# The last attention product of a hybrid decoder layer, moved from behind product unit 7 to behind unit 3

### Which function is being tuned?

```python
gates = jax.nn.sigmoid(gate_logits.reshape(bsz, s_len, N_BRANCH, D_MODEL))
branches = (out_a, out_b, out_c, out_d)
merged = gates[:, :, 0, :] * (branches[0] @ w_branch[0])
for i in range(1, N_BRANCH):
    merged = merged + gates[:, :, i, :] * (branches[i] @ w_branch[i])
x = x + rms_norm(merged @ w_out, g_post_mix)
```

```python
s = (jnp.einsum('bqhn,bkhn->bhqk', qn, k_nope, preferred_element_type=F32)
     + jnp.einsum('bqhr,bkr->bhqk', qr, k_rope, preferred_element_type=F32)) * scale
s = jnp.where(kpos[None, :] <= qpos[:, None], s, -jnp.inf)
p = jax.nn.softmax(s, axis=-1).astype(v.dtype)
return jnp.einsum('bhqk,bkhd->bqhd', p, v)
```

### Which lines change?

Three things are reordered; no instruction is added or removed. On TensorE the attention product of pair 3 stands behind unit 3 instead of unit 7. On ScalarE its rounding stands ahead of the split of chunk C_OUT instead of behind it. On VectorE its low part stands behind the gating of unit 3, ahead of the two halves of chunk C_OUT, instead of behind the gating of unit 7. Semaphores and their counts stay as they are.

```diff
--- before.py
+++ after.py
@@ -297,7 +297,7 @@
         TAIL = 3
         SCORES_AFTER = (13, 17, 21, 25)
         VALUES_AFTER = (17, 21, 25)
-        LAST_VALUES_AFTER = 7
+        LAST_VALUES_AFTER = 3
         BLOCKS = [(a, b) for a in range(4) for b in range(4)]
         FIRST_ORDER = [(g, t) for g in range(2) for t in range(T)]
         PROJ_ORDER = [(g, t) for t in range(T) for g in range(2)]
@@ -758,9 +758,9 @@
                         side_step(l, s)
                         split(l, s + 3)
 
-                split(l, C_OUT)
                 act.wait_ge(attn_psum, nth(l, 4, 3))
                 branch_hi(l, 3, psum[:, 2, :])
+                split(l, C_OUT)
                 split(l, C_OUT + 1)
                 split_half(l, C_OUT + 2, 0)
                 merged_hi(l, 0)
@@ -1220,12 +1220,12 @@
                 pair_transpose(l, 3, BLOCKS[13:])
                 gate_unit(l, 2)
                 gate_unit(l, 3)
+                branch_lo(l, 3, ORDER_D, psum[:, 2, :])
                 split_half(l, C_OUT, 0)
                 gate_unit(l, 4)
                 split_half(l, C_OUT, 1)
                 for n in range(5, 8):
                     gate_unit(l, n)
-                branch_lo(l, 3, ORDER_D, psum[:, 2, :])
                 split_half(l, C_OUT + 1, 0)
                 gate_unit(l, 8)
                 split_half(l, C_OUT + 1, 1)
```

### What does the profiler show before the change?

One profiled execution on the slowest core, in us unless ns is written; L12 is line 12 of the kernel. 1 busy time (PEld: TensorE's weight loads), 2 busy tenths in 40 slices (PEclk: granted clock), 3 DMA queues, 4 the chain that ended last, 5 costly groups with the idle time before them and its releaser, 6 DMA issues.

```text
span 790.4 us, 11023 instructions
## 1 busy us (share of the span) xinstructions
PE 779.2 (99%) x4005; PEld 653.8 (83%) x4005; DVE 542.3 (69%) x794; ACT 413.7 (52%) x647; POOL 63.2 (8%) x86
## 2 busy tenths in 40 slices
PE   9999999999999999999999999999999999999997
PEld 6898788877888888888889988888678888888885
DVE  5677776789777566655666867766988756565663
ACT  7566665543475445444546574655336745444441
POOL 1210000006110000000020000000233000000000
PEclk9999999999999999999999999999999999999999
DMA  9696555544466656667826856555544666557631
GB/s 314 175 291 209 178 168 163 187 159 127 143 207 216 204 181 186 189 195 215 279 67 197 283 161 187 182 164 162 158 155 136 203 222 188 187 186 206 178 120 54
DMA packets 88201, 145.87 MB, mean 185 GB/s; under 512 B 10316, under 2 KB 51556, under 8 KB 88164
## 3 DMA queue, kind: packets, MB, share of 16 engines
q1 hardware_dynamic: 88020, 145.24, 58.8%
q10 hardware_dynamic: 144, 0.13, 0.0%
HBM read 144.31 MB, written 1.05 MB: 184 GB/s over the span
## 4 chain that ended last, share of the span: by engine, by line
PE 94%; DVE 4%; ACT 1%; issue 1%; POOL 0%; POOLq 0%; DVEq 0%
PE banks L1393 23%; PE banks L1395 23%; PE banks L1394 23%; PE banks L1441 11%; PE banks L1442 5%; PE banks L1445 2%; DVE w_lo L871 1%; DVE probsT L993 1%; PE banks L1613 1%; PE banks L1444 1%; PE banks L1496 1%; PE banks L1405 1%; PE banks L1481 1%; PE banks L1451 1%; DVE rows L1139 1%; ACT w_hi L532 1%
## 5 line engine op out<-in xcount | busy, mean ns | idle before, releaser
L871 DVE TENSOR_TENSOR w_lo<-raw,w_hi 128x1024 fp32r<-128x1024 f32 (+1 forms) x256 | 304.8, 1220 | 113.0 <-ACT w_hi L532 112.3
L532 ACT CAST w_hi<-raw 128x1024 fp32r<-128x1024 f32 (+1 forms) x256 | 257.4, 1043 | 105.7 <-PE banks L1445 46.1
L1393 PE MATMUL banks<-w_hi,xT_both 128*128 128x512 f32 (+2 forms) x472 | 181.9, 385 | 0.5 <-DVE w_lo L871 0.5
L1395 PE MATMUL banks<-w_hi,xT_both 128*128 128x512 f32 (+2 forms) x472 | 178.4, 378 | 0.0
L1394 PE MATMUL banks<-w_lo,xT_both 128*128 128x512 f32 (+2 forms) x472 | 178.4, 378 | 0.0
L1441 PE MATMUL banks<-xT_both,w_hi 128*128 128x512 f32 x364 | 130.4, 397 | 0.0
L1393 PE MATMUL banks<-w_hi,brT_hi 128*128 128x512 f32 x320 | 126.2, 394 | 3.4 <-DVE rows L1139 3.4
L1395 PE MATMUL banks<-w_hi,brT_lo 128*128 128x512 f32 x320 | 124.7, 390 | 0.0
L1394 PE MATMUL banks<-w_lo,brT_hi 128*128 128x512 f32 x320 | 124.6, 389 | 0.0
L1393 PEld LDWEIGHTS banks<-w_hi,xT_both 128*128 128x128 f32 x472 | 88.7, 188 | 20.7 <-issue 2.2
L1395 PEld LDWEIGHTS banks<-w_hi,xT_both 128*128 128x128 f32 x472 | 88.7, 188 | 16.4
(11 more groups left out here) (200 smaller groups left out, 750.5 us busy)
## 6 DMA issues: line engine op xcount, KB each, us to landing
raw<-in_w_in_dram SPq DMA_DIRECT2D x88, 512.0 KB, 4.6
raw<-in_w_mlp_in_dram SPq DMA_DIRECT2D x64, 512.0 KB, 4.6
raw<-in_w_mlp_out_dram SPq DMA_DIRECT2D x64, 512.0 KB, 4.3
raw<-in_w_branch_dram SPq DMA_DIRECT2D x16, 512.0 KB, 4.0
raw<-in_w_out_dram SPq DMA_DIRECT2D x16, 512.0 KB, 3.7
gate_th<-in_w_in_dram SPq DMA_DIRECT2D x8, 512.0 KB, 8.4
raw<-in_w_in_dram SPq DMA_DIRECT2D x8, 352.0 KB, 6.0
x<-in_x_dram SPq DMA_DIRECT2D x4, 256.0 KB, 4.6
```

Of the source, the lines that this page charges most:

```text
L532: nc.scalar.copy(w_hi[:, c % RING, h * n:(h + 1) * n], raw_of(q)[:, 0:n]).then_inc(hi_ready, 1)
L871: v.tensor_tensor(w_lo[:, c % RING, cut], raw_of(q)[:, 0:n], w_hi[:, c % RING, cut].bitcast(F32), ALU.subtract).then_inc(lo_ready, 1)
L1393: nc.tensor.matmul(dst, l_hi, r_hi, start=first, stop=False)
L1395: return nc.tensor.matmul(dst, l_lo, r_hi, start=False, stop=last)
```

### How fast was the old version?

| | |
|---|---|
| time, median of 3 runs | 791.68 us (791.65 to 792.19) |
| profiled execution | 792.19 us, span 790.4 us |
| TensorE matmul (PE) busy | 779.2 us, 99% |
| TensorE weight load (PEld) busy | 653.8 us, 83% |
| VectorE (DVE) busy | 542.3 us, 69% |
| ScalarE (ACT) busy | 413.7 us, 52% |
| GpSimd (POOL) busy | 63.2 us, 8% |
| chain that ended last | PE 94%, DVE 4%, ACT 1% |

### What happened to the run time?

Run time went up by 0.85%.

The changed kernel takes 798.68 us (median of 6 runs, 798.05 to 799.38); the kernel before takes 792.05 us in 6 runs (791.65 to 792.19). The ratio is 1.0085, with a 95% interval of 1.0072 to 1.0098: 6.6 us are lost, where 3.6 were forecast, and the time lies 0.9 us above the stated range. The profiled execution took 797.89 us, with a span of 796.2 us.

The account below looks back on a forecast made before the run. TensorE was taken to bound the kernel: 2.0 us later at unit 8 less 0.2 made 1.8 us a layer, 3.6 us in two, so 791.68 becomes 795.3 us, range 794.3 to 797.8.

Parts of the forecast that it names:

- TensorE sets the end, and there was no gain to have: Both layers: TensorE bounds the stage; the chain behind the last attention product is not late, so pulling it forward wins nothing.
- the time at which the operand is ready, and the start of the product: First layer: transposes still end at 175.90, product starts at about 176.0, and unit 8 starts 2.0 us later.
- One reading in it: First layer, before the change: TensorE did unit 4 and most of units 5 and 6 during the time it would now stand.
- nothing hangs on the order of the two other engines: VectorE's gatings in each layer: they move back by about 1.5 us and keep ahead of TensorE.
- a fall of the clock over the pause: TensorE's pause of 4.4 us: its full-speed clock could fall, an upward risk; no separate size or chance given.
- what comes back behind the units: Transposes of the merged rows, where VectorE was slightly late before: 0.2 us taken off the loss in each layer.

### Why the direction was right and the size was not

**What happened.** The moved attention product came to the head of TensorE's queue 4.3 us before VectorE had finished transposing its operand, once in each layer, and TensorE had nothing else to do. That cost twice. The wait itself cost 2.7 us over the two layers, and the granted clock, which fell to half during the pause and stayed there for some time after it, cost about 4.0 us more: with 24 filler transposes in the pause, and the operand just as late, the kernel took 794.67 us instead of 798.68, against 791.93 before the change. (Against 798.34 us, with TensorE's order changed alone, the filled pause is worth 3.7 us.)

**Right: TensorE sets the end, and there was no gain to have.** I said that the chain behind the product (rounding, low part, unit 10) was not late, so an earlier product wins nothing. With the product behind unit 5, where its operand is just ready, the kernel took 792.22 us, a ratio of 1.0004 (0.9994 to 1.0013). The 0.36 us that it gained up to unit 8 went into a wait for the merged rows.

**Right: the time at which the operand is ready, and the start of the product.** I read from the transposes' end at 175.90 us that the product would start at about 176.0; it started at 176.10, after a pause of 4.26 us. I expected the units up to unit 8 to be 2.0 us late in a layer by this alone. With the pause filled, unit 8, the fifth behind the moved product, starts at 182.47 instead of 180.41; of these 2.06 us, 0.15 were there before the stage, so it is 1.9. One reading in it was wrong: I said that before the change TensorE had done unit 4 and most of units 5 and 6 by 176.0 us. Unit 5 starts at 174.77 there and unit 6 only at 176.66, so it was units 4 and 5. No term of the sum rests on it.

**Right: nothing hangs on the order of the two other engines.** I let the gatings slide by 1.5 us and stay ahead of TensorE. In the changed kernel unit 4's gating ends 2.3 us later (181.24 against 178.94), and TensorE waits for none of them. With TensorE's order changed alone the kernel took 798.34 us, the loss of the whole change.

**Wrong, the step that failed: the clock was left out of the sum.** I named a fall of the clock over the pause only as a risk upward, priced it at nothing in the 3.6 us, and closed the range at 797.8. It measured 4.0 us. From the product to unit 8 the changed kernel took 8.96 us in the first layer and 7.84 in the second, against 6.37 and 6.38 with the pause filled. The trace of the kernel before could not show this: its longest wait in the stage is 1.3 us, and its clock stays at full speed. But a price could have been estimated from its rows: the product and the four units behind it are 6.4 us of work, and if the half clock lasted over all of it, they would take 12.8. That is as much as 6.4 us for a layer, and it called for a wider range upward.

The Trainium skill (TensorE: Matmul & The Clock Gate, What's actually happening) says that the default state is throttled and that activity releases the throttle. This case agrees: a granted clock of 0.50 behind the pause, 1.00 again after TensorE had worked on, and 1.00 in the same stretches once the pause was filled. The same page (Terms) puts the penalty at about the throttled time times the missing share of the clock. An estimate by it, over the whole time at half clock, is 3.4 us for the 6.8 us of the first layer, where 2.6 were measured, and 1.7 for the 3.4 us of the second, where 1.5 were measured. A part of that time is pause, in which the clock cost nothing: the product starts at 176.10 us with and without the filler. Over the time in which TensorE worked, from 176.10 to about 181.7 us, it is 2.8 us, and 1.6 in the second layer, closer to what was measured.

**Mis-sized: what comes back behind the units.** I took off 0.2 us in a layer for waits of the kernel before that a later TensorE no longer has. It is 0.6. Here are the kernel before and then the one with the pause filled, TensorE's timeline at the transposes of the merged rows and in the output projection:

```profile
190.10 1.24 PE L1413 MATMUL banks<-ident,rows 128*128 128x128 f32 x8
191.10 0.48 PE L1393 MATMUL banks<-w_hi,brT_hi 128*128 128x512 f32 x1
...
198.54 0.50 PE L1393 MATMUL banks<-w_hi,xT_both 128*128 128x512 f32 x1 [0.24 <-DVE w_lo L871]
```

```profile
191.99 1.03 PE L1413 MATMUL banks<-ident,rows 128*128 128x128 f32 x8
192.78 0.47 PE L1393 MATMUL banks<-w_hi,brT_hi 128*128 128x512 f32 x1
...
199.98 0.50 PE L1393 MATMUL banks<-w_hi,xT_both 128*128 128x512 f32 x1
```

The delay is 2.06 us at unit 8, 1.89 at the transposes (190.10), 1.68 behind them (191.10) and 1.44 at 198.54. The first 0.17 us were not in my sum at all: before, units 8 and 9 start slowly behind the product and take 2.89 us, and with the product moved away they take 2.72. Another 0.21 come back at the transposes, and 0.24 in the output projection, about half of it at a wait for the low part of a weight. So the wait alone costs 1.9 - 0.6 = 1.3 us in a layer by the traces, and 2.7 in both by the times, against the 3.6 forecast. The miss of 3.0 us is +4.0 from the clock and about -0.9 from this. The changed kernel, later still, got 1.1 us back in each layer, as its delay at the start of the second layer shows: unit 3's last matmul there starts at 563.01 instead of 559.45, 3.6 us late, after 4.65 at the first layer's unit 8.

### What carries over to other kernels?

On an engine that works strictly in order and sets the end, put a product no earlier than its operand is ready; look up the end of the operand's last producer in the timeline, and fill the time before it with work that is free to run. Before moving anything forward, check that the engine that sets the end waits for its result. Here only ScalarE did, idle for 6.8 us in each layer before it rounded the product, and nothing hung on that: TensorE waited for none of it. Where a change makes TensorE stand for some microseconds, price the slower clock of the work behind the pause as well as the pause: here it was the larger part.

### What did the hardware show that was not expected?

With the last transposes moved ahead of the first gatings, TensorE stood for 2.8 us, and after that pause the clock fell in both layers of the profiled run; eight of ten runs have a lower mean granted clock (0.992 to 0.994, where the other two have 0.998 and 1.000). In the first layer of the profiled run the clock was still 1.00 when the product started at 175.00 us, and it fell only after the work had begun again. The stretches of half a microsecond show it (stretch, length, busy us and count of PE, PEld, DVE, ACT, POOL, granted clock, DMA share, GB/s):

```profile
175.00:175.50 0.50, 0.50 (x6) 0.35 (x8) 0.50 (x1) 0.00 (x0) 0.00 (x0) 1.00 0.00 0
175.50:176.00 0.50, 0.50 (x7) 0.17 (x3) 0.50 (x2) 0.00 (x0) 0.00 (x0) 0.56 0.00 0
```

The same pause of 4.3 us in the same program came with 6.8 us at half clock in the first layer and 3.4 us in the second. What decides how long the half clock lasts was not tried. Idle time of 1.6 us behind 24 small transposes left the clock at full speed, as did the waits of 1.3 us of the kernel before.
